# Two heads' attention values in one PSUM bank and their sums in a second, by matmuls of 64 columns

### What does this kernel compute?

```python
def dilated_window_attn(q, k, v, window, dilation):       # per head, blocks of n = window // dilation keys and the block before
    ...
    s = jnp.where(mask[None, :, None, None], s, -jnp.inf)
    m = jnp.max(s, axis=-1, keepdims=True)
    p = jnp.exp(s - m)
    den = jnp.sum(p, axis=-1, keepdims=True)
    o = jnp.einsum('bnrhqk,bnkrhd->bnqrhd', (p / den).astype(v.dtype), vv)
    lse = (m + jnp.log(den))[..., 0]
    ...

def dilated_attention_mixer(q, k, v, cos, sin):
    ...
    outs, lses = zip(*[dilated_window_attn(q, k, v, w, d) for (w, d) in ((128, 1), (512, 4), (2048, 16))])
    wts = jax.nn.softmax(jnp.stack(lses, 0), axis=0)
    o = jnp.sum(wts[..., None] * jnp.stack(outs, 0), axis=0)
    return o.reshape(B, S, ATT_WIDTH).astype(q.dtype)

def reference(x, mem, ...):
    cos, sin = rope_tables(x.shape[1], HEAD_DIM)
    for l in range(2):
        h = rms_norm(x, g_mix_pre[l])
        a_val, a_gate, b_x, b_gate, q, k, v = jnp.split(h @ w_in[l], IN_SPLITS, axis=-1)
        y_a = conformer_conv_mixer(a_val, a_gate, ...)     # depthwise convolution of 31 taps, layer norm, silu
        y_b = griffin_recurrent_mixer(b_x, b_gate, ...)    # 4 taps, two gates, linear recurrence
        y_c = dilated_attention_mixer(q, k, v, cos, sin)   # 8 heads of 64
        y = jnp.concatenate([y_a, y_b, y_c], axis=-1) @ w_out[l]
        x = x + rms_norm(y, g_mix_post[l])
        ...                                                # cross-attention into 256 tokens, then the gated FFN of 2816
    return x
```

### What does the change do?

A value block becomes 64 columns wide, and each head's values go to its own half of the partitions of bank 4. The sums are taken by matmuls of their own into bank 5, with 64 columns of the constant tile MEAN (1/1024) as weights; the logarithm scales by 1024. For the pattern with dilation 16 the sums of a head are one matmul of 512 columns where the values are 16 of 32. DVE copies one bank instead of two, ACT takes one logarithm over 128 partitions straight from bank 5, one step earlier, and DVE multiplies once over 128 partitions, one step earlier. The columns of ones, and the POOL memset that wrote them, are gone, so that the values' staging tile, their DRAM tensor and the tile VR hold 128 instead of 192 elements in a row. EYE moves to a fixed address.

```diff
-            act.copy(out=VS[:, blk % 2, :, :].rearrange("p a (c d) -> p a c d", c=3)[:, :, 0:3:2, :],
-                     in_=ps[bk.bank(tile)].rearrange("p (a c d) -> p a c d", a=4, c=2)).then_inc(
+            act.copy(out=VS[:, blk % 2, :, :].rearrange("p a c -> p (a c)"), in_=ps[bk.bank(tile)]).then_inc(
...
-        pool.memset(VS.rearrange("p s a c -> p (s a c)"), 1.0).then_inc(*bk.hit("ones_v", ("ones_v", l)))
...
     def v_block(p, pat, n, hh):
-        return VR[:, bk.slot("vr", (p, pat)), n, 64 * hh:64 * hh + 128]
+        return VR[:, bk.slot("vr", (p, pat)), n, rows(hh)]
...
-        tile = ("o", l, p, m)
+        tile, sums = ("o", l, p, m), ("od", l, p, m)
+        ones = MEAN[:, 0:64]
         if pat == 0 and i == 0:
-            b, emptied = bk.open_tile(tile, 2, at=4)
+            b, emptied = bk.open_tile(tile, at=4)
...
             for r in range(16):
                 for hh in range(2):
-                    mm = pe.matmul(ps[4 + hh][:, r:TB:16], v_block(p, 2, r, hh), P2[:, r // 4, hh, 128 * (r % 4) + 32 * m:128 * (r % 4) + 32 * m + 32],
-                                   start=r == 0, stop=False)
+                    pe.matmul(ps[4][rows(hh), r:TB:16], v_block(p, 2, r, hh), P2[:, r // 4, hh, 128 * (r % 4) + 32 * m:128 * (r % 4) + 32 * m + 32],
+                              start=r == 0, stop=False)
+            b, emptied = bk.open_tile(sums, at=5)
+            for w in bk.due("pe", *emptied):
+                pe.wait_ge(*w)
+            for hh in range(2):
+                mm = pe.matmul(ps[5][rows(hh), :].rearrange("p (q a b) -> p a b q", a=4, b=4), ones,
+                               P2[:, :, hh, :].rearrange("p a (b q) -> p a b q", b=4)[:, :, :, 32 * m:32 * m + 32], start=True, stop=False)
...
             for hh in range(2):
-                mm = pe.matmul(ps[4 + hh][:, cols], v_block(p, pat, n, hh), src[:, hh, c - nq:c], start=False,
-                               stop=t in LAST and j == len(parts) - 1)
+                pe.matmul(ps[4][rows(hh), cols], v_block(p, pat, n, hh), src[:, hh, c - nq:c], start=False,
+                          stop=t in LAST and j == len(parts) - 1)
+            for hh in range(2):
+                mm = pe.matmul(ps[5][rows(hh), cols], ones, src[:, hh, c - nq:c], start=False, stop=t in LAST and j == len(parts) - 1)
...
-            if t - 3 in LAST:
-                act_den(act, l, *LAST[t - 3])
+            if t - 2 in LAST:
+                act_den(act, l, *LAST[t - 2])
...
-        for w in bk.due("act", ("o_out", l, p, m), *([("attn", l, (n - 2) // 4, (n - 2) % 4)] if n >= 2 else [])):
-            act.wait_ge(*w)
-        act.activation(out=R2[0:64, n % 2, :], in_=OS[64:128, n % 2, 0, :], func=AF.Ln)
-        act.activation(out=R2[64:128, n % 2, :], in_=OS[0:64, n % 2, 1, :], func=AF.Ln).then_inc(*bk.hit("rinv", ("r_ln", l, p, m)))
+        tile = ("od", l, p, m)
+        for w in bk.due("act", ("full", tile), *([("attn", l, (n - 2) // 4, (n - 2) % 4)] if n >= 2 else [])):
+            act.wait_ge(*w)
+        act.activation(out=R2[:, n % 2, :], in_=ps[5], func=AF.Ln, scale=float(D)).then_inc(*bk.hit("rinv", ("r_ln", l, p, m), ("emptied", tile)))
...
-                for w in bk.due("dve", ("full", tile), *([("rinv", l, (n - 2) // 4, (n - 2) % 4)] if n >= 2 else [])):
+                for w in bk.due("dve", ("full", tile), *([("attn", l, (n - 2) // 4, (n - 2) % 4)] if n >= 2 else [])):
                     dve.wait_ge(*w)
-                dve.tensor_copy(out=OS[:, n % 2, :, :].rearrange("p a t -> p (a t)"), in_=pair(4)).then_inc(
+                dve.tensor_copy(out=OS[:, n % 2, :], in_=ps[4]).then_inc(
                     *bk.hit("o_out", ("o_out", l, p, m), ("emptied", tile)))
-            if t - 4 in LAST:
-                p, m = LAST[t - 4]
+            if t - 3 in LAST:
+                p, m = LAST[t - 3]
...
-                for hh in range(2):
-                    ins = dve.tensor_tensor(out=QT[rows(hh), p, tbs(m)], in0=OS[rows(hh), n % 2, hh, :], in1=R2[rows(hh), n % 2, :], op=ALU.mult)
-                ins.then_inc(*bk.hit("attn", ("attn", l, p, m)))
+                dve.tensor_tensor(out=QT[:, p, tbs(m)], in0=OS[:, n % 2, :], in1=R2[:, n % 2, :], op=ALU.mult).then_inc(
+                    *bk.hit("attn", ("attn", l, p, m)))
...
-    o = put("VR", [128, 5, 16, 192], BF16, ha)
+    o = put("VR", [128, 5, 16, 128], BF16, ha)
...
-    o = put("VS", [128, 2, 4, 192], BF16, o)
+    o = put("VS", [128, 2, 4, 128], BF16, o)
...
-    o = put("OS", [128, 2, 2, TB], F32, o)
+    o = put("OS", [128, 2, TB], F32, o)
...
-    dr["vd"] = nc.dram_tensor("vd", [4, S, 192], BF16).ap()
+    dr["vd"] = nc.dram_tensor("vd", [4, S, 128], BF16).ap()
```

More of the change, by code:

```diff
@@ L35 @@
 SEMAPHORES = ["setup_sp", "setup_pool", "masks", "xin0", "xin1", "xin2", "xin3", "xin4", "sqv", "xst0", "xst1", "xre0", "xre1", "consts", "full", "sq", "rs", "h", "x",
-              "y", "ynorm", "ws0", "ws1", "ws2", "ws3", "wv", "gw", "csn0", "csn1", "ones_v", "rope", "rot", "mv0", "mv1", "mv2", "mv3", "xf0", "xf1", "xf2", "vs", "vd0", "vd1",
+              "y", "ynorm", "ws0", "ws1", "ws2", "ws3", "wv", "gw", "csn0", "csn1", "rope", "rot", "mv0", "mv1", "mv2", "mv3", "xf0", "xf1", "xf2", "vs", "vd0", "vd1",
               "vr0", "vr1", "vr2", "vr3", "vr4", "pexp", "o_out", "rinv", "attn", "diag", "glu_s", "glu", "conv", "ln", "silu",
@@ L448, in act_project @@
             tile = ("v", l, blk)
-            for w in bk.due("act", ("full", tile), ("ones_v", l), *([("v_out", l, blk - 2)] if blk >= 2 else [])):
+            for w in bk.due("act", ("full", tile), *([("v_out", l, blk - 2)] if blk >= 2 else [])):
                 act.wait_ge(*w)
-            act.copy(out=VS[:, blk % 2, :, :].rearrange("p a (c d) -> p a c d", c=3)[:, :, 0:3:2, :],
-                     in_=ps[bk.bank(tile)].rearrange("p (a c d) -> p a c d", a=4, c=2)).then_inc(
+            act.copy(out=VS[:, blk % 2, :, :].rearrange("p a c -> p (a c)"), in_=ps[bk.bank(tile)]).then_inc(
                 *bk.hit("vs", ("v_staged", l, blk), ("emptied", tile)))
@@ L714, in pe_values @@
             for hh in range(2):
-                mm = pe.matmul(ps[4 + hh][:, cols], v_block(p, pat, n, hh), src[:, hh, c - nq:c], start=False,
-                               stop=t in LAST and j == len(parts) - 1)
-        mm.then_inc(*bk.hit("full", ("pv_done", l, u), *([("full", tile)] if t in LAST else []),
+                pe.matmul(ps[4][rows(hh), cols], v_block(p, pat, n, hh), src[:, hh, c - nq:c], start=False,
+                          stop=t in LAST and j == len(parts) - 1)
+            for hh in range(2):
+                mm = pe.matmul(ps[5][rows(hh), cols], ones, src[:, hh, c - nq:c], start=False, stop=t in LAST and j == len(parts) - 1)
+        mm.then_inc(*bk.hit("full", ("pv_done", l, u), *([("full", tile), ("full", sums)] if t in LAST else []),
                             *([("v_used", l, p, pat)] if m == 3 and i == 1 else [])))
@@ L1662, in sbuf_map @@
     o = put("RT", [128, 4, TB], F32, o)
-    o = put("VS", [128, 2, 4, 192], BF16, o)
+    o = put("VS", [128, 2, 4, 128], BF16, o)
     o = put("IDENT", [128, 128], BF16, o)
     o = put("GW", [128, 4, 128], BF16, o)
-    o = put("OS", [128, 2, 2, TB], F32, o)
+    o = put("OS", [128, 2, TB], F32, o)
     o = put("R2", [128, 2, TB], F32, o)
     o = put("AC1", [128, 2, TB], F32, o)
-    put("EYE", [128, 32], BF16, o)
+    put("EYE", [128, 32], BF16, z + 86272)
     t["AC"] = [t["AC0"], t["AC1"]]
```

### What did one profiled run look like?

How to read it: one execution, slowest core, us unless ns; L and a number is a source line. 1 busy time by engine, 2 the same in 40 slices (tenths; PEclk the granted TensorE clock), 3 DMA queues, 4 the chain that set the end, 5 groups by cost and what they waited for, 6 DMA issues and landing times.

```text
span 2297.2 us, 32544 instructions; the slowest of 8 cores (2271.1 to 2297.2 us)
## 1 busy us (share of the span) xinstructions
PE 2071.5 (90%) x11549; PEld 972.1 (42%) x11760; DVE 1218.9 (53%) x1169; ACT 1199.1 (52%) x1619; POOL 496.8 (22%) x534
## 2 busy tenths in 40 slices
PE   4999887899989999999989988788999899999995
PEld 1444443455434444444434444344544344444442
DVE  2643454265449750887055545443535797159813
ACT  2314886577655632665232268675765555255521
POOL 1110111110004530444111111111100345135420
PEclk9998998999999999999999999889999999999998
DMA  9576222772014553566467742055610345535633
GB/s 219 109 145 147 66 58 88 161 106 46 1 19 74 88 78 55 92 115 108 72 113 167 139 136 69 18 170 97 101 19 1 55 74 93 76 58 107 118 57 98
DMA packets 147388, 207.49 MB, mean 90 GB/s; under 512 B 59680, under 2 KB 82464, under 8 KB 147232
## 3 DMA queue, kind: packets, MB, share of 16 engines
q0 software_dynamic: 67456, 114.40, 33.5%
q1 hardware_dynamic: 62880, 84.71, 11.9%
q10 hardware_dynamic: 16896, 6.29, 1.0%
HBM read 279.41 MB, written 23.07 MB: 132 GB/s over the span
## 4 chain that ended last, share of the span: by engine, by line
PE 60%; ACT 11%; DVE 8%; issue 8%; SPq 7%; DMA 6%; POOL 1%; DVEq 0%; ACTq 0%; POOLq 0%
PE psum L343 20%; PE psum L1318 13%; PE psum L1161 5%; PE psum L1136 5%; SPq L609 4%; PE psum L332 3%; SPq L1043 3%; PE psum L683 2%; PE psum L677 2%; PE psum L715 2%; DMA WS<-w_up 2%; PE psum L205 1%; PE psum L217 1%; DMA MT<-memT 1%; ACT PP L786 1%
## 5 line engine op out<-in xcount | busy, mean ns | idle before, releaser
L343 PE MATMUL psum<-HB,WS 128*128 128x512 bf16 x1380 | 311.3, 383 | 14.8 <-DMA WS<-w_up 11.1
L343 PE MATMUL psum<-HA,WS 128*128 128x512 bf16 x1380 | 309.2, 382 | 10.8 <-ACT RS L229 6.0
L1318 PE MATMUL psum<-G,WD 128*128 128x512 bf16 x1377 | 306.3, 379 | 1.6
L382 ACT ACTIVATE SQY<-psum 128x1024 bf16<-128x1024 f32 x96 | 98.2, 1023 | 354.8 <-PE psum L1318 250.5
L1416 POOL TENSOR_TENSOR G<-GT,UU 128x1024 bf16<-128x1024 f32 x88 | 216.6, 2462 | 204.5 <-ACT GT L1350 121.7
L1371 DVE SCALAR_TENSOR_TENSOR GT<-psum,PAR,GT 128x1023 f32<-128x1023 f32 x88 | 112.5, 1279 | 244.7 <-ACT GT L1340 244.3
L343 PEld LDWEIGHTS psum<-HB,WS 128*128 128x128 bf16 x1408 | 137.2, 99 | 185.8 <-issue 27.5
L343 PEld LDWEIGHTS psum<-HA,WS 128*128 128x128 bf16 x1408 | 137.5, 98 | 178.4 <-issue 16.7
L1318 PEld LDWEIGHTS psum<-G,WD 128*128 128x128 bf16 x1408 | 137.8, 98 | 166.1
L361 POOL DMA_DIRECT2D WS<-w_up x176 | 98.3, 559 | 467.9 <-PE psum L343 364.3
L786 ACT ACTIVATE PP<-psum 128x1024 bf16<-128x1024 f32 (+2 forms) x128 | 120.1, 949 | 34.0 <-PE psum L683 32.8
(11 more groups left out here) (159 smaller groups left out, 3110.0 us busy)
## 6 DMA issues: line engine op xcount, KB each, us to landing
WS<-w_up POOLq DMA_DIRECT2D x176, 256.0 KB, 4.2
WD<-w_dn POOLq DMA_DIRECT2D x64, 352.0 KB, 4.3
VR<-vd SPq DMA_DIRECT2D x24, 768.0 KB, 6.2
WS<-w_in POOLq DMA_DIRECT2D x64, 256.0 KB, 5.4
XA<-xT SPq DMA_DIRECT2D x16, 512.0 KB, 12.1
XB<-xT SPq DMA_DIRECT2D x16, 512.0 KB, 14.8
WS<-w_out POOLq DMA_DIRECT2D x32, 256.0 KB, 4.4
WK<-w_mkv POOLq DMA_DIRECT2D x16, 512.0 KB, 12.8
```

The lines of the kernel that those rows point to most:

```text
L343: mm = pe.matmul(ps[b + tq], WS[:, s, kc, :], rhs(kc, tq), start=kc == 0, stop=kc == 7)
L1318: mm = pe.matmul(ps[b + tq], WD[:, n % 3, i, :], G[:, gc, tbs(tq)], start=gc == 0, stop=gc == NGC - 1)
```

### How fast was the old version?

| | |
|---|---|
| time, median of 3 runs | 2297.54 us (2294.72 to 2297.72) |
| the profiled execution: its time, span of its slowest core | 2299.12 us, 2297.2 us |
| spans of the 8 cores | 2271.1 to 2297.2 us |
| mean granted TensorE clock of the cores | 0.963 to 0.970 |
| PE busy | 2071.5 us (90%) |
| ACT busy | 1199.1 us (52%) |
| DVE busy | 1218.9 us (53%) |
| POOL busy | 496.8 us (22%) |

### Faster or slower?

Change in run time: -1.7%.

| | before | after |
|---|---|---|
| time, median | 2296.13 us (2290.72 to 2297.72, 4 runs) | 2254.8 us (2251.95 to 2259.86, 4 runs) |
| span of the slowest core, profiled execution | 2297.2 us | 2253.6 us |
| two mixing stages together, median of 8 cores | 437.2 us | 401.9 us |

The ratio is 0.9827, with a 95% interval of 0.9802 to 0.9851: 41 us faster. The third line is from the first mask matmul of a stage (line 677 before, 675 after) to the last one of its values, read for each core from the starts that the trace gives for the two lines: 218.1 and 219.1 us before, 202.8 and 199.1 us after. So 35 of the 42 us between the median spans of the cores (2288.5 and 2246.8 us) came out of these stages, and 6 us out of the rest of the kernel.

What follows compares the result with a forecast made beforehand. No single engine was taken to bound the mixing stage, but a chain of waits through matmuls with ACT and DVE pieces. Logarithm and eviction gave 15 us over both layers, less some 4 us: 11 us gain, 2286.5 us, range 2263 to 2304.

Steps and rivals of the forecast that it cites:

- a pair of 64-column matmuls costs what one of 128 columns does: PE, values matmuls: narrow pairs overlap, so eight strided ones stay near 1.05 us, six contiguous ones near 0.61 us.
- the small matmuls halve and the two sums take it back: PE: 32 small matmuls fall from 1.11 to 0.55 us; two new 512-column sums give 0.5 us back; no net change.
- the logarithm saved is worth its share of the chain: ACT, mixing stages: one of two 628 ns logarithms goes, 32 times; 2.3% of the path, 5.0 us a layer.
- the shorter copy is worth 5 us: DVE copy falls from 1225 ns to 0.65 us; half the eviction, 1.1% of the path, 2.4 us a layer.
- the logarithm's new place costs 4 us: ACT: logarithm must empty the sums' bank before PE goes on, and queues behind an exponential; some 4 us taken off.
- PE's 19.7 us: Time PE stands before line 702; the prediction said the shorter DVE copy also shortens it.
- The method behind the sum: Mixing stage, 219 us: path shares of one logarithm (2.3%) and half the eviction (1.1%) added, 7.4 us a layer.
- the strongest danger: 64-column pairs do not overlap: lines 702 and 715 roughly double, about 2360 us; held unlikely; slower overall 0.23.

### Why the prediction had the direction right and the size too small

The main cause first. The larger part of the 41 us came because ACT takes the logarithm of the sums straight from PSUM, in one instruction, without waiting for DVE's copy. With that wait put back (and the two-bank copy that it needs, at the same steps) the kernel took 2278.7 us, 27.3 us above a kernel without it on the same chip; with the later position of before as well it took 2277.3 us, 19.1 us above a kernel on the same chip that had DVE's old work but not the wait (two runs). Over the two mixing stages alone the same two comparisons give 24.1 and 9.0 us, and 18.2 and 11.9 us against the changed kernel itself. PE pays it mostly as time in which it stands for exponentials: 34.2 us over both stages before (mean of eight cores), 16.0 us after, 32.2 us with the wait put back at the same steps. With the logarithm in two instructions again the kernel took 2269.2 us against 2254.8 us, 12.2 us of it in the stages. The 64-column matmuls, from which the change has its name, gave nothing: alone on the kernel before the ratio was 1.0013 (0.9994 to 1.0032), and the change with the full-width matmuls kept in had all of the gain, 0.9814 (0.9790 to 0.9837).

What the wait looks like can be read in the trace of the kernel before, core 0, on ACT, DVE and PE from 340 to 360 us:

```profile
...
341.15 1.39 DVE L933 TENSOR_TENSOR QT<-OS,R 64x512 bf16<-64x512 f32 x2 [3.88 <-ACT R L801]
...
343.06 1.02 ACT L786 ACTIVATE PP<-psum 128x1024 bf16<-128x1024 f32 x1 [0.25 <-PE psum L683]
...
345.70 2.94 DVE L1007 TENSOR_TENSOR_SCAN T<-T,T 128x1024 f32<-128x1024 f32 x1
348.56 1.25 DVE L992 SCALAR_TENSOR_TENSOR U<-BX,PAR,U 128x1024 f32<-128x1024 f32 x1
...
352.12 1.21 DVE L925 COPY OS<-psum 128x1024 f32<-128x1024 f32 x1
...
353.48 1.87 PE L702 MATMUL psum<-P,VR 128*128 128x32 bf16 x32 [8.11 <-DVE OS L925]
353.49 0.63 ACT L797 ACTIVATE R<-OS 64x512 f32<-64x512 f32 x1 [6.99 <-DVE OS L925]
```

The two engines wait for each other in turn: DVE stands 3.88 us before the product of one block, since ACT's result comes late, and only then does the scan and the convolution taps of the recurrence, before it comes to the copy of the next block at 352.12 us. ACT, which runs its instructions in the order of its program, stands 6.99 us before the logarithm, and PE 8.11 us before the next block. Here ACT's wait lies inside PE's, so this place shows the dependence and not its price. The same place in the kernel after, core 0, 320 to 345 us:

```profile
...
333.87 0.60 ACT L805 ACTIVATE R<-psum 128x512 f32<-128x512 f32 x1
...
334.56 0.64 ACT L808 ACTIVATE R<-R 128x512 f32<-128x512 f32 x1
...
335.25 1.02 ACT L793 ACTIVATE PP<-psum 128x1024 bf16<-128x1024 f32 x1
...
338.70 0.68 DVE L932 COPY OS<-psum 128x512 f32<-128x512 f32 x1
...
339.52 1.06 PE L701 MATMUL psum<-P,VR 128*64 128x32 bf16 x32 [4.37 <-DVE OS L932]
```

The logarithm starts at 333.87 us, 4.8 us before DVE's copy, the next exponential goes on behind it, and PE stands 4.37 us. Each of the two long waits was also followed by slower matmuls: the granted clock was 1.00 ahead of both waits (343 to 346 us before, 333 to 335.2 us after) and at its lower level, 0.50, right behind them (353.4 to 355.2 us, and 339.5 to 344.5 us), and the 32 small matmuls took 1.87 us behind the wait instead of 1.11 us, 1.06 us instead of 0.69 us after. Over both stages the same matmuls kept PE busy for 370.3 us with the wait put back at the same steps and for 365.2 us in the changed kernel (medians of eight cores). That ScalarE and VectorE take their instructions strictly in order is also stated by the Trainium skill, page "Perfetto Trace Analysis", section "Tensor Engine Instruction (MATMUL, LD_WEIGHTS)"; the traces agree, since the exponential of 335.25 us runs behind the logarithm here, and there nothing of ACT ran in the 6.99 us before the logarithm.

Point by point:

- That a pair of 64-column matmuls costs what one of 128 columns does: right. Sixteen halves took 1.06 us, eight full ones 1.05 us. The Trainium skill, page "TensorEngine Tiling (Array Packing)", section "Key Properties", says that different tiles can load weights and multiply in parallel; these numbers agree.
- That the small matmuls halve and the two sums take it back: right. In the kernel after the small ones start 0.53 us before the sums, which take 0.60 us by the timeline, against 1.11 us for all before; from the first start to the start of what follows them it is 0.94 us before and 0.92 us after.
- That the logarithm saved is worth its share of the chain, 10 us over both layers: near. Put back, it cost 14.4 us between medians, 9.4 us by the two ratios (0.9868 less 0.9827), 12.2 us over the two stages.
- That the shorter copy is worth 5 us: of that order. The copy's and the product's length together, put back, took the stages from 401.9 to 404.8 us and the time to about 2258 us (two runs), differences that the spread between cores could make. PE's wait for the copy, 20.1 us over both stages before and 8.6 us after (mean of eight cores), came back only to 13.9 us with that.
- That the logarithm's new place costs 4 us, since it has to empty the sums' bank and queues behind an exponential: this is the step that failed. The cost is there (PE waited 7.0 us for it over both stages, mean of eight cores), but the prediction booked only that side. The other side, that ACT no longer waits for DVE, was put at nothing. Depending on which two kernels are compared it was worth 9 to 24 us in the two stages and 19 to 27 us between whole times; the saved logarithm was worth 12.2 us in the stages. It stood in the trace of before: ACT waited 25.9 us for the copy, in five waits, longer than PE's 19.7 us, which the prediction quoted.
- The method behind the sum failed with it. Shares of the chain by line price each instruction by its own length. The chain shows a stall like the one above mostly as DVE's work of the recurrence and as issue time, under lines that the change doesn't touch, so a dependence that goes away has no share of its own.
- That the strongest danger was pairs that don't overlap, with 2360 us: it didn't come, by the same 1.06 us.

Another reading is that PE's own rate sets the pace of the stage. The runs give it no support and do not rule it out: with PSUM written without a stride the eight matmuls of a unit took 0.62 instead of 1.05 us, and the kernel stayed at 0.9991 (0.9963 to 1.0019), but the granted clock in the stages also fell, from 0.905 and 0.91 to 0.83 and 0.865.

What stays open: the pieces do not add up. Over the two stages the second logarithm (12.2 us), DVE's work (2.9 us) and the order (11.9 us, with the longer copy in it once more) sum to at most 27.0 of 35.3 us, and each is good to some 4 us. The rest may need them together, as two logarithms standing behind one wait would; or it may be the narrower values tile, its transfers and the missing memset. Neither was run. How much of the gain came through the higher granted clock was not separated from the waits, and the 6 us outside the stages were not traced to a cause.

### What carries over to other kernels?

Before pricing a change by the lengths of the instructions it shortens, list the waits between engines that it removes, and look up for each of them in the trace who stood there and for how long. An engine in the middle of the path (here ACT, whose exponentials PE needs) is better not made to read through a copy that another busy engine makes, when it can read the source: one operand moved from the copy to PSUM was worth 9 us or more over both stages, where 19 us of DVE work less in each was worth 2.9 us. It has a price, since the bank is then held until that engine has read it (7.0 us of PE's waits here). Halving the columns of a matmul while doubling their number changed nothing by itself; it was worth doing for the layout that it makes possible.

### What did the runs show of the hardware?

- Writing every 4th PSUM column, eight matmuls of 128 columns took 1.05 us, adjacent columns 0.62 us. Two halves of 64 columns side by side suffer the same stride (1.06 us for 16). The 32 small ones, writing every 16th column, took 1.11 and without a stride 0.96 us. The Trainium skill, page "SBUF — State Buffer", section "Door 1: The DMA port swizzle", says that PSUM has lines of 8 bytes and that non-contiguous access slows matmuls; the runs agree in the direction.
- The faster matmuls of the run without a stride came with a lower granted clock: 0.78 against 0.90 from 200 to 260 us of core 0, and a mean of 0.954 to 0.961 over the whole kernel against 0.963 to 0.970 before.
- Small matmuls of 64 columns side by side, 32 of them, went by in 0.53 us, about 17 ns each; with 128 columns they were about 29 ns apart (32 in 0.94 us, from the starts of lines 702 and 715 in the trace before).
- Behind a wait of 8.11 us PE's clock was granted at 0.50 for its first matmuls, and behind one of 4.37 us for about 5 us; 1.00 had been granted ahead of both.
